# A two-layer decoder trunk: first sigmoids ahead of the second tile's squares, three taps later, P4 and P3 one step later

**Trace summary.** How to read it: one execution, slowest core, us unless ns; L and a number is a source line. 1 busy time by engine, 2 the same in 40 slices (tenths; PEclk the granted TensorE clock), 3 DMA queues, 4 the chain that set the end, 5 groups by cost and what they waited for, 6 DMA issues and landing times.

```text
span 2753.0 us, 38716 instructions; the slowest of 8 cores (2736.7 to 2753.0 us)
## 1 busy us (share of the span) xinstructions
PE 2635.0 (96%) x12837; PEld 1246.6 (45%) x12837; DVE 1537.6 (56%) x2408; ACT 1023.1 (37%) x1681; POOL 131.7 (5%) x220
## 2 busy tenths in 40 slices
PE   5899998999999999999999999999999999999998
PEld 1544445444454444544445444444445444454443
DVE  3664457644656545564456654575555754546545
ACT  2531135312443233533346243362433633245223
POOL 2010000100000000000000000000000000000000
PEclk8999999999999999999999999999999999999999
DMA  7899928999454231343255222342246414234221
GB/s 147 222 214 206 183 33 212 205 221 235 143 179 151 94 121 66 123 149 123 102 190 185 95 103 92 123 153 92 94 157 209 153 62 137 93 108 138 85 85 62
DMA packets 148624, 381.71 MB, mean 139 GB/s; under 512 B 8784, under 2 KB 86736, under 8 KB 117584
## 3 DMA queue, kind: packets, MB, share of 16 engines
q0 software_dynamic: 68320, 209.73, 29.5%
q1 hardware_dynamic: 80112, 169.51, 19.7%
HBM read 328.87 MB, written 96.47 MB: 155 GB/s over the span
## 4 chain that ended last, share of the span: by engine, by line
PE 71%; DVE 9%; ACT 7%; issue 6%; DMA 4%; SPq 1%; DVEq 0%; ACTq 0%; POOL 0%; POOLq 0%
PE ps L555 31%; PE ps L469 18%; PE ps L410 4%; PE ps L450 4%; PE ps L379 3%; PE ps L351 3%; PE ps L346 2%; PE ps L489 2%; DVE H L996 2%; PE ps L389 2%; DVE X L1165 1%; SPq L1505 1%; PE ps L335 1%; ACT NSD L868 1%; DVE SIG L1218 1%
## 5 line engine op out<-in xcount | busy, mean ns | idle before, releaser
L555 PE MATMUL ps<-F,W 128*128 128x512 bf16 x4096 | 897.1, 379 | 2.5 <-DVE F L1175 2.5
L555 PEld LDWEIGHTS ps<-F,W 128*128 128x128 bf16 x4096 | 399.9, 98 | 488.2 <-issue 8.6
L469 PE MATMUL ps<-H,W 128*128 128x512 bf16 x2560 | 564.6, 379 | 16.1 <-DVE H L996 16.1
L1265 DVE TENSOR_TENSOR X<-ps,X 128x512 f32<-128x512 f32 x512 | 351.4, 690 | 403.0 <-PE ps L555 402.8
L469 PEld LDWEIGHTS ps<-H,W 128*128 128x128 bf16 x2560 | 250.1, 98 | 323.3 <-issue 27.7
L833 ACT ACTIVATE SIG<-ps 128x512 f32<-128x512 f32 x160 | 95.4, 596 | 393.8 <-PE ps L469 391.4
L450 PE MATMUL ps<-MIX,W 128*128 128x512 bf16 x1024 | 229.3, 382 | 8.6 <-DMA MIX<-gad 6.5
L1175 DVE TENSOR_TENSOR F<-ps,SIG 128x512 bf16<-128x512 f32 x160 | 110.2, 690 | 142.8 <-ACT SIG L833 142.7
L996 DVE SCALAR_TENSOR_TENSOR H<-X,PV,NSD 128x512 bf16<-128x512 f32 x208 | 149.4, 744 | 43.3 <-ACT NSD L737 43.3
L1175 DVE TENSOR_TENSOR F<-ps,RT 128x512 bf16<-128x512 f32 x160 | 110.4, 690 | 109.5 <-ACT RT L833 109.4
L450 PEld LDWEIGHTS ps<-MIX,W 128*128 128x128 bf16 x1024 | 100.3, 98 | 129.4 <-issue 15.8
(11 more groups left out here) (125 smaller groups left out, 2511.2 us busy)
## 6 DMA issues: line engine op xcount, KB each, us to landing
W<-wbd POOLq DMA_DIRECT2D x132, 1024.0 KB, 7.5
wbd<-W SPq DMA_DIRECT2D x44, 1024.0 KB, 11.4
W<-w_ff POOLq DMA_DIRECT2D x32, 1024.0 KB, 38.6
W<-tapd SPq DMA_DIRECT2D x24, 1024.0 KB, 5.1
W<-ssd POOLq DMA_DIRECT2D x24, 1024.0 KB, 7.2
X<-xT SPq DMA_DIRECT2D x64, 256.0 KB, 8.4
outT<-X SPq DMA_DIRECT2D x16, 1024.0 KB, 5.2
MIX<-xT SPq DMA_DIRECT2D x48, 256.0 KB, 4.6
```

Of the source, the lines that this page charges most:

```text
L469: mm = pe.matmul(bank(b), lhsT=W[:, s, dc, (hc % 4) * 128:(hc % 4 + 1) * 128], rhs=H[:, dc, tsl(tt)], start=(dc == 0), stop=(dc == 7))
L555: mm = pe.matmul(bank(b), lhsT=W[:, s, hc, (dco % 4) * 128:(dco % 4 + 1) * 128], rhs=Fb[:, tt, hc, :], start=first and hc == hcs[0], stop= ...
L1265: dve.tensor_tensor(out=xs(dco, tt), in0=bank(ff2_bank.get((i, q, tt, dco), 0)), in1=xs(dco, tt), op=ALU.add).then_inc(*C.tick("xf", i, q, ...
```

**Timings so far.**

- timed runs: 2814.2, 2758.57, 3233.3 us
- profiled execution, its own time: 2754.17 us
- its span (slowest core, core 4): 2753.0 us
- spans of the 8 cores: 2736.7 to 2753.0 us
- granted TensorE clock, mean of a core: 0.989 to 0.993
- TensorE busy: 2635.0 us (96%)
- VectorE busy: 1537.6 us (56%)
- ScalarE busy: 1023.1 us (37%)
- chain that ended last, by engine: PE 71%, DVE 9%, ACT 7%, issue 6%, DMA 4%

**Computes.**

```python
for l in range(2):
    h = rms_norm(x, norm1_g[l])
    u_a, v_a, val_b, gate_b = split(h @ w_in[l], 4)            # 512 columns each
    a = gelu(u_a) * (tril(w_s) @_positions layer_norm(gelu(v_a)) + b_s)   # chunks of 128
    g = val_b * sigmoid(gate_b)
    c = causal_depthwise_conv(g, width=31) + conv_b
    c = silu(group_layer_norm(c))
    x = x + concat([a, c]) @ w_out[l]                          # 1024 x 1024
    h = rms_norm(x, norm2_g[l])
    x = x + relu(h @ w_ff1[l])**2 @ w_ff2[l]                   # 1024 x 4096, 4096 x 1024
out = rms_norm(x, final_g)
```

**Patch.** Four edits of order; no instruction is added or left out.

- In the first pass, ScalarE's squares of tile 1 move from ahead of tile 0's sigmoids to behind the fourth of them.
- VectorE builds the last five tap pieces (15 to 19: one padding piece and four products) of the first two passes in two parts: 15 and 16 where all stood, 17 to 19 behind the eviction of convolution group 1.
- In a quarter of seven products P5(j) goes ahead of P4(j-1), and at the end P4(3) and P3(3) each come one output column later.
- The loads of x for tile 1 wait for the third instead of the fifth piece of the first weights.

```diff
                 p6(j)
+                p5(j)
                 if j:
                     p4(j - 1)
-                p5(j)
                 p2(j)
...
                 ff2_part(i, q, 0, dco, held[dco], early, True, False)
-                if dco == 0:
+                if dco == 1:
                     p4(3)
-                elif dco == 1:
+                elif dco == 2:
                     p3(3)
...
         rstd1(0, 0)
-        for dc in range(8):
-            square(0, "n1", 1, dc, xs, "v")
         for i in range(NL):
...
                 tanh(i, 0, gi)
                 if i == 0 and gi == 3:
+                    for dc in range(8):
+                        square(0, "n1", 1, dc, xs, "v")
                     rstd1(0, 1)
...
             conv_evac(i, 0)
             if nb == 0:
-                for k in range(15, 20):
+                for k in range(15, 17):
                     taps(i, k)
             v_stat(i, 1)
             conv_red(i, 1)
             conv_evac(i, 1)
+            if nb == 0:
+                for k in range(17, 20):
+                    taps(i, k)
             v_stat(i, 2)
...
-        on.wait_ge("wk4", 0)
+        on.wait_ge("wk2", 0)
         for dc in range(8):
             x_load(0, 1, dc)
```

**Effect.** About level: a run takes 0.22% less time than it did.

Over 20 runs each the kernel after has a median of 2758.07 us and the kernel before one of 2763.64 us. The ratio is 0.9978 with a 95% interval of 0.997 to 0.9986, which is about 6 us of 2760; it leaves out executions in which one die ran at a lower clock, which the two medians contain. The profiled execution took 2750.65 us, with a span of 2749.6 us. The kernel became faster, by well under half of the 16 us that the prediction's sum came to.

What follows compares the result with a forecast made beforehand. TensorE, busy 96% of the span, was taken as the bound, so only its gaps could be won. Gains of 2.5 + 7 + 7, about 16 us off 2758.57 us, gave 2743 us, range 2727 to 2780.

Steps and rivals of the forecast that it cites:

- the prediction's sum: Whole kernel: 2.5 us at the start, 7 us from the taps and 7 us in the quarters, about 16 us off.
- The quarters of seven products: Twelve quarters: two u3 waits cost 15.8 us; P4 one product later covers the smaller; 0.6 us each, 7 us in all.
- a longer chain into the last hidden block: Quarters of seven products: the chain into the last hidden block gives back part of the gain; no separate size given.
- The taps: First two layers: moving three of four tap products cuts about 3.4 us of each channel-sum wait; 3.5 us a layer counted.
- The local estimate: Later taps, first two layers: 5 us net a layer from shorter channel-sum waits and less time at clock 0.52.
- The discount: Later taps: 5 us a layer cut to 3.5 us, for full DMA engines and the later 6.5 us gather wait.
- the strongest way to the other side: Later tap stores delay weight copies and gather, taking all first-two-layer gains; P4's chain stalls the quarter's end; about 2765 us.
- The start: Tile 0's fourth gated product begins about 7 us earlier; H of tile 1 only about 2.5 us earlier, squares preceding its norm.

**Why the prediction was wrong.**

The kernel became about 6 us faster where 16 us were forecast: 7 us in the quarters of seven products, 7 us from the later taps and 2.5 us at the start. The direction was right and the size was not. **The main cause: in the quarters one part of the change takes back most of what another part wins, and what the taps win is lost while the gather is under way.** In the kernel before with only the end move (P4(3) and P3(3) one output column later) the time fell to 0.9955 of before, about 12.4 us; with only P5 ahead of P4 it rose to 1.0035, about 9.7 us; together they leave about 3 us. The whole change without P5 ahead of P4 measured 0.9954, beside 0.9978 with it. With the later taps alone the time was 1.0002 of before (0.9987 to 1.0018).

*The quarters of seven products, 7 us forecast.* The prediction took TensorE's two waits for the sum u3 in a quarter, 0.36 and 0.94 us, which stand before P4(2) and P4(3), and let P4's later place cover the smaller one at no cost but a longer chain into the last hidden block. That is the step that failed. The wait for u3 is the point at which TensorE, with 6.04 us of work for a column block, meets a loop of VectorE and ScalarE that takes 6.71 us and forms u3 among its sums. Moving a product of that work ahead of the wait doesn't make the loop come sooner. And the loop's first turn, the sum c21(0), needs P4(0), which P5 ahead of it brings one product, 0.86 us, later. In the traces c21(0) starts 7.18 us into the quarter before and 8.04 us after, and the interval from one quarter's start to the next grew from 53.41 to 54.28 us with P5 ahead of P4 alone. At the quarter's end it is different: there TensorE has work that doesn't hang on the loop, and putting a second output column in front of P4(3) took the wait of 0.94 us away (interval 52.49 us). The prediction did expect part of the gain to go back, but through the last hidden block's chain; in the kernel after TensorE waits for that chain only once, for 0.4 us. With both, the interval is 53.22 us, which gives 0.19 us a quarter, 2.3 us in all, where 0.6 us each was counted.

*The taps, 5 us a pass estimated, 3.5 us counted.* The local estimate held: the third channel mean came 4.48 us sooner on the slowest core although H of tile 1 had started 0.49 us later, which is 5 us. The discount failed: next to nothing of it was left, as the time of the later taps alone shows. In the same passes TensorE then waits for the gather, a store and a load through DRAM in a stretch in which the DMA engines are full, and that wait grew from 6.5 to 12.3 us on the slowest core. The gain is lost in the gather's store: counted from the start of H in the first pass, its issue moved from 56.9 to 52.3 us in the median of the cores, but the load that waits for it to land was issued at 67.0 us, beside 67.2 us. The prediction named this as the strongest way to the other side and then counted only 1.5 us of 5 for it. One reason is shown in part: the later taps hold the stores behind them in the queue back, so the DMA engines stand nearly idle from 95 to 100 us (share 0.06, beside 1.00 before), and the stretch in which they are full starts about 5 us later. With the weight copies put ahead of the tap stores the output projection went on 2.4 us sooner behind the start of H in the first pass, but the time stayed at 0.9975, so that is the smaller share. For the rest, what runs beside the gather is the likely cause, in that kernel the load of the next weights from GpSimd's queue. Of this the Trainium skill, "DMA: Bandwidth & Descriptors", section "Issuing engines are not separate DMA queues", says that transfers from the scalar, sync and gpsimd engines all run on the same 16 DMA engines and interleave. The traces agree: in the kernel with the copies first the two queues together filled the engines from 105 to 132 us (70.5% and 36.6%) while the gather's store took 10.3 us to land, beside 2.6 us as the median over the whole kernel after. Which transfer costs how much of it wasn't tried.

*The start, 2.5 us forecast.* The sigmoids did come ahead of the squares, and the wait before the fourth gated product fell from 11.31 to 1.20 us on the slowest core. But that product was to begin 7 us earlier and began 3.6 us earlier (42.7 us in the median of the cores, beside 46.3), and H of tile 1 started at 56.2 us, beside 56.8. The prediction let the earlier loads of x cost nothing. They took DMA time from the last weight pieces (waits of 3.26 and 1.19 us before the last two), and so the first sigmoid waited for TensorE. With these loads back at their old place the product began at 37.4 us, 8.9 us earlier than before, and H at 49.5 us. TensorE's clock has a part in it: with the shorter waits for weights that product's matmuls took 1.89 us on seven of eight cores, beside 3.2 to 3.6 us on five of eight in the kernel after. What the earlier H is worth at the end is open: the only execution took 2747.96 us, and the spans of its cores are no shorter on average than those of the whole change.

*The sum.* At the output projection's go-on behind the gather in the second pass the kernel after is 2.3 us ahead of the kernel before (478.8 and 481.1 us in the median of the cores), and the quarters add 2.3 us. That is 4.6 us, within the 4 to 8 us that the interval of the ratio allows; it rests on one profiled execution of each, in which the cores lie up to about 12 us apart at that point.

*The other side* was put at 2765 us: the taps' gain lost to the full DMA engines, and P4's chain stalling the quarter's end by more than it saves. The first came about. The second did not in this form: with the whole change P4(3) has no wait, and the loss comes at the loop's start; it cancelled gain and made nothing slower than before.

**What to carry to other kernels.**

Before a wait is filled with other work, see whether it is slack or the point where the engine meets a slower loop of other engines: compare the loop's period (here 6.71 us) with the engine's own work in it (6.04 us). In such a loop do not put off what the loop's first turn needs (here 0.86 us later at the start cost 0.87 us a quarter), and keep independent work for its end. Whether bringing that first product forward would win time, no run here tried. A gain ahead of a transfer in a stretch with full DMA engines counts for nothing until the transfer itself is shown to land sooner.

**What the runs showed of the hardware that was not expected.**

Intervals of 0.2 us have to be read with the count of the row in view. From the start of one quarter to the next the kernel before takes 53.41 or 53.42 us on six cores, and the interval reads 53.63 or 53.64 us on cores 0 and 6, in all six pairs of quarters; with P4(3) and P3(3) one output column later and nothing else changed it reads 52.48 or 52.49 and about 52.70 us in five of the six. The cores are not slower: on cores 0 and 6 the second quarter's first row holds three matmuls and not four, and the next row starts 0.65 us behind it and not 0.86 us. The first matmul, 0.22 us, is missing from the trace, so the quarter seems to start later; counted from that next row the interval is 53.41 or 53.42 us there too. A difference of that size would pass for the 0.19 us that the change gained in a quarter.

After a gap of 4.09 us in TensorE's work the stretch from 95 to 100 us had a granted clock of 0.52 before, about the lower of the two levels (1.2 of 2.4 GHz), and 0.79 from 100 to 105 us. In the kernel after, with gaps of 0.69 and 1.02 us in its place, the granted clock stayed at 1.00 in both stretches.
